# State-space stage with twenty projection products between its eight steps

**Profile.** The page is one execution under the profiler, slowest core; times in us unless marked ns, Lnnn a source line. Parts: engine busy times, 40 slices in busy tenths (PEclk is TensorE's granted clock), DMA queues, the critical chain, the costliest instruction groups (busy, mean ns, idle before and its releaser), DMA issues.

```text
span 3360.7 us, 25348 instructions
## 1 busy us (share of the span) xinstructions
PE 2921.7 (87%) x8611; PEld 1469.9 (44%) x8611; DVE 1142.2 (34%) x2228; ACT 561.5 (17%) x1144; POOL 214.5 (6%) x205
## 2 busy tenths in 40 slices
PE   7755998879999999989996699999883999999994
PEld 4322444434444444555554444444443444444442
DVE  4897412453341001455555510131442111111113
ACT  1100002103341001433333300001310000000000
POOL 3233000120000000000000000000002000000001
PEclk9877999899999999999997799999895999999997
DMA  4000200112130000100001041121044699999987
GB/s 126 26 0 0 107 0 25 51 63 56 29 103 25 19 22 19 38 20 20 19 0 51 1 156 50 63 75 63 0 163 145 218 333 331 335 344 334 333 326 288
DMA packets 182590, 367.70 MB, mean 109 GB/s; under 512 B 10500, under 2 KB 55936, under 8 KB 182496
## 3 DMA queue, kind: packets, MB, share of 16 engines
q1 hardware_dynamic: 166960, 315.54, 26.8%
q0 software_dynamic: 10928, 34.21, 2.9%
q10 hardware_dynamic: 4608, 16.78, 1.2%
HBM read 320.86 MB, written 45.65 MB: 109 GB/s over the span
## 4 chain that ended last, share of the span: by engine, by line
PE 64%; DVE 16%; issue 8%; DVEq 4%; ACT 3%; POOL 2%; DMA 2%; POOLq 1%; SPq 0%; ACTq 0%
PE psum L179 60%; DVEq L1612 4%; DVE ho_mx L1613 3%; ACT e L1456 2%; DVE wmix L1613 1%; DVE rot L1613 1%; DVE wmix L1997 1%; DVE wcos L1613 1%; PE psum L941 1%; PE psum L1252 1%; POOLq L644 1%; DVE qkv L1613 1%; POOL xr L645 1%; DVE gr L1613 1%; DVE qkv L1968 0%
## 5 line engine op out<-in xcount | busy, mean ns | idle before, releaser
L179 PE MATMUL psum<-regA,ring 128*128 128x512 f32 x1536 | 668.4, 595 | 10.7 <-issue 5.1
L179 PE MATMUL psum<-ring,regA 128*128 128x384 f32 (+1 forms) x1280 | 460.1, 515 | 16.8 <-ACT qkv L1415 15.1
L179 PEld LDWEIGHTS psum<-regA,ring 128*128 128x128 f32 x1536 | 291.8, 191 | 380.8 <-issue 380.8
L179 PE MATMUL psum<-slots,xgT 128*128 128x512 f32 x1024 | 448.5, 596 | 1.4 <-DVE xgT L2194 1.4
L179 PEld LDWEIGHTS psum<-ring,regA 128*128 128x128 f32 x1280 | 241.5, 193 | 211.4 <-issue 69.4
L179 PEld LDWEIGHTS psum<-slots,xgT 128*128 128x128 f32 x1024 | 193.4, 191 | 233.7 <-issue 231.8
L179 PE MATMUL psum<-slots,aT 128*128 128x512 f32 x512 | 225.1, 592 | 0.9 <-DVE aT L2208 0.9
L179 PE MATMUL psum<-regB,ring 128*128 128x512 f32 x512 | 222.3, 592 | 0.0
L2194 DVE TENSOR_TENSOR xgT<-psum,cols 128x1024 f32<-128x1024 f32 x32 | 39.2, 1225 | 471.1 <-PE psum L1252 417.2
L179 PEld LDWEIGHTS psum<-regB,ring 128*128 128x128 f32 x512 | 97.3, 190 | 122.5 <-issue 122.5
L179 PEld LDWEIGHTS psum<-slots,aT 128*128 128x128 f32 x512 | 94.9, 190 | 108.7 <-issue 108.7
(11 more groups left out here) (469 smaller groups left out, 2664.8 us busy)
## 6 DMA issues: line engine op xcount, KB each, us to landing
slots<-in_w_gate_up_dram SPq DMA_DIRECT2D x64, 2048.0 KB, 14.9
slots<-in_w_down_dram SPq DMA_DIRECT2D x32, 2048.0 KB, 9.9
ring<-in_w_in_dram SPq DMA_DIRECT2D x40, 512.0 KB, 6.0
ring<-in_w_in_dram SPq DMA_DIRECT2D x9, 2048.0 KB
y_scratch<-ys ACTq DMA_DIRECT2D x32, 512.0 KB, 8.5
x_scratch<-xr SPq DMA_DIRECT2D x24, 512.0 KB, 2.6
ring<-in_w_out_dram SPq DMA_DIRECT2D x4, 2048.0 KB
xr<-x_scratch SPq DMA_DIRECT2D x16, 512.0 KB, 4.0
```

The costliest lines, as they stand in the source:

```text
L179: last = nc.tensor.matmul(o, l, r, start=(n == 0), stop=(n == len(terms) - 1))
```

**Starting point.**

| What | Before |
|---|---|
| Device time, median of 3 (lowest to highest) | 3360.11 us (3359.46 to 3360.26) |
| Span of the profiled execution | 3360.7 us |
| PE busy, whole span | 2921.7 us (87%) |
| DVE busy, whole span | 1142.2 us (34%) |
| ACT busy, POOL busy, whole span | 561.5 us (17%), 214.5 us (6%) |
| 200 to 250 us: PE, DVE, ACT busy | 30.32, 48.08, 1.06 us of 50 |
| 200 to 250 us: POOL busy, records | 18.50 us, 8 |
| 200 to 250 us: granted clock of PE | 0.76 |
| 450 to 500 us: PE, DVE busy, granted clock | 50.00, 7.09 us of 50, 1.00 |

**Task.**

```python
z = x @ w_in                                  # 1024 x 1024 by 1024 x 2560
u_a, v_a, g_a, x_b, g_b, q_x, g_x = split(z)  # widths 512 512 512 256 256 256 256
# branch a: v_a = layer_norm(gelu(v_a)); mixed = w @ v_a + b; y_a = gelu(u_a) * mixed * silu(g_a)
# branch b: a complex state-space layer, 16 groups of 64 states over 16 channels
lam_bar = exp(lam * step)
bu = b_bar @ x_b                              # per group and position
h[t] = lam_bar * h[t-1] + bu[t]               # 1024 positions
y = gelu((c_mat @ h).real + d_skip * x_b)
y_b = y * sigmoid(y @ glu_w + glu_b) * silu(g_b)
# branch x: attention of q_x over mem @ w_k, mem @ w_v, times silu(g_x)
x = layer_norm(alpha * x + concat(y_a, y_b, y_x) @ w_out)
# second block: gated recurrence, attention, memory attention, 32 experts (not touched)
```

**Change tried.** Twenty products (g_b in four halves, q_x in four, v in eight tiles, g_x in four) are put between the steps as `filler(u)`, each with eight terms, into two halves of one psum pair; two or three of them stand between the inputs and the outputs of a step. x_b alone is projected ahead of the steps, and ahead of the turning of mem. ScalarE makes the copies and the scaled halves from which the step tables grow, and VectorE one multiply-add per half; VectorE grows the tables of step s+1 inside step s. B and C are kept as two blocks each, of which a step takes 32 rows or 32 columns, so its matmuls use 32x128 or 128x32 weights. Two of the four products of GpSimd go back in place, and all outputs share one psum pair. The constants of the later recurrence and the rotary tables are computed in steps 1 and 2, the norm of v after the last step and in place; g_x no longer follows the heads. Buffers move accordingly, and the weights of u and of the gate use slots 2 and 3.

```diff
         PARAMS = 16 * 17
+        FILL = ([("gb", n) for n in range(4)] + [("q", n) for n in range(4)] + [("v", n) for n in range(NT)]
+                + [("gx", n) for n in range(4)])
+        FILL_AT = (0, 3, 5, 8, 10, 13, 15, 18, 20)
...
-            slot_wait(sp, 1)
+                if t == 4:
+                    xs_load(2, 0, S("xb_w_full"), 16)
+                if t == NT - 1:
+                    xs_load(2, XA, slot_full[2], LOADED)
+            loads[2] += 1
+            slot_wait(sp, 3)
             for m, key in enumerate(("xa_w_k", "xa_w_v")):
-                sp.dma_start(ring[:, 1, :, XA * m:XA * (m + 1)], I[key][0].rearrange("(k p) n -> p k n", p=P)
-                             ).then_inc(slot_full[1], 16 + 16 * m)
-            loads[1] += 1
-            slot_load(sp, 0, I["w_in"][0], GM)
-            sp.wait_ge(S("branch_b"), 2)
-            slot_load(sp, 1, I["w_in"][0], 0)
-            slot_load(sp, 2, I["w_in"][0], 2 * GM)
+                sp.dma_start(ring[:, 3, :, XA * m:XA * (m + 1)], I[key][0].rearrange("(k p) n -> p k n", p=P)
+                             ).then_inc(slot_full[3], 16 + 16 * m)
+            loads[3] += 1
             slot_load(sp, 3, I["w_in"][0], 3 * GM + 2 * SSM)
+            slot_load(sp, 2, I["w_in"][0], GM)
+            sp.wait_ge(once("bt_ready"), nth("bt_ready", 1))
             for m, key in enumerate(("gm_ln_g", "gm_ln_b")):
                 sp.dma_start((gm_g, gm_b)[m], I[key][0].rearrange("h d -> (h d)").partition_broadcast(P)
                              ).then_inc(S("vectors_in"), 16)
+            slot_load(sp, 2, I["w_in"][0], 0)
+            slot_load(sp, 3, I["w_in"][0], 2 * GM)
+            sp.wait_ge(S("branch_b"), 2)
             slot_load(sp, 0, I["w_out"][0], 0)
             slot_load(sp, 1, I["w_out"][0], HALF)
...
-                for n, (tab, g) in enumerate(((c, re), (sn, im), (sn, re), (c, im))):
-                    if s:
+                for n, (o, tab, g) in enumerate(((hbuf[0], c, re), (hbuf[1], sn, im), (re, sn, re), (im, c, im))):
+                    if s and n < 2:
                         pool.wait_ge(S("h_used"), 4 * (s - 1) + n + 1)
-                    nc.gpsimd.tensor_tensor(hbuf[n], tab, g, ALU.mult).then_inc(S("h_ready"), 1)
+                    nc.gpsimd.tensor_tensor(o, tab, g, ALU.mult).then_inc(S("h_ready"), 1)
 
 
             pool.wait_ge(S("vectors_in"), 32 + 32)
...
-            nc.tensor.transpose(pair[3][:, 0:P], rows, ident).then_inc(once("cols_turned"), 1)
-
-            slot_ready(pe, 0)
...
+            pe.wait_ge(S("xt_copied_v"), NT)
+            pe.wait_ge(S("xt_copied_a"), NT)
+            for f in range(2):
+                if f == 1:
+                    pe.wait_ge(once("cols_ready"), nth("cols_ready", 1))
+                for c in range(2):
+                    last = products(pair[2 + f][:, c * HALF:(c + 1) * HALF],
+                                    [(ring[:, 2, k, f * P:(f + 1) * P], regA[:, k, c * HALF:(c + 1) * HALF])
+                                     for k in range(KT)])
+                last.then_inc(S("xs_ready"), 1)
+            for t in (NT, NT + 1):
+                turn_input(t)
...
-                for s in range(ST):
-                    last = nc.tensor.transpose(pair[m][:, s * P:(s + 1) * P], blockB[:, s, m], ident)
-                last.then_inc(once("bt_turned"), 1)
+            for f in range(2):
+                for m in range(2):
+                    last = nc.tensor.transpose(pair[1][:, HALF + (2 * f + m) * P:HALF + (2 * f + m + 1) * P],
+                                               blockB[:, f, m], ident)
+            last.then_inc(once("bt_turned"), 1)
 
             def state_input(s):
+                j, f = s % 4, s // 4
                 if s == 0:
-                    pe.wait_ge(once("bt_ready"), nth("bt_ready", 2))
+                    pe.wait_ge(once("bt_ready"), nth("bt_ready", 1))
                     pe.wait_ge(once("ct_ready"), nth("ct_ready", 2))
+                    pe.wait_ge(once("kv_taken"), nth("kv_taken", 1))
                 else:
                     pe.wait_ge(S("bx_taken"), s)
                 for m in range(2):
                     for c in range(2):
-                        last = nc.tensor.matmul(pair[m][:, c * HALF:(c + 1) * HALF], BT[:, s, m],
-                                                xb[:, s // 4, c * HALF:(c + 1) * HALF], start=True, stop=True)
+                        last = nc.tensor.matmul(pair[m][:, c * HALF:(c + 1) * HALF], BT[32 * j:32 * j + 32, f, m],
+                                                xb[32 * j:32 * j + 32, f, c * HALF:(c + 1) * HALF],
+                                                start=True, stop=True)
                 last.then_inc(S("bx_ready"), 1)
+
+            def filler(u):
+                kind, n = FILL[u]
+                if u >= 2:
+                    pe.wait_ge(S(f"fill_taken{u % 2}"), u // 2)
+                o = pair[3][:, (u % 2) * HALF:(u % 2 + 1) * HALF]
+                c = n % 2
+                if kind == "gb":
+                    if n == 0:
+                        slot_ready(pe, 2)
+                    terms = [(ring[:, 2, k, XA + (n // 2) * P:XA + (n // 2 + 1) * P], regA[:, k, c * HALF:(c + 1) * HALF])
+                             for k in range(KT)]
+                elif kind == "v":
+                    if n == 0:
+                        slot_ready(pe, 2)
+                    terms = [(regA[:, k, n * P:(n + 1) * P], ring[:, 2, k]) for k in range(KT)]
+                else:
+                    if n == 0 and kind == "q":
+                        slot_ready(pe, 3)
+                    f = n // 2 + 2 * (kind == "gx")
+                    terms = [(ring[:, 3, k, f * P:(f + 1) * P], regA[:, k, c * HALF:(c + 1) * HALF]) for k in range(KT)]
+                products(o, terms).then_inc(S("fill_ready"), 1)
+                if (kind, n) in (("gb", 3), ("v", NT - 1)):
+                    slot_done(pe, 2)
+                elif (kind, n) == ("gx", 3):
+                    slot_done(pe, 3)
 
             state_input(0)
             for s in range(ST):
-                f = s // 4
+                j, f = s % 4, s // 4
                 if s + 1 < ST:
                     state_input(s + 1)
-                for n, w in enumerate((0, 1, 2, 2)):
+                for u in range(FILL_AT[s], FILL_AT[s + 1]):
+                    filler(u)
+                if s == 4:
+                    pe.wait_ge(S("yd_ready"), 1)
+                re, im = gr[s % 2], gi[s % 2]
+                for n, (w, h_) in enumerate(((0, hbuf[0]), (1, hbuf[1]), (2, re), (2, im))):
                     pe.wait_ge(S("h_ready"), 4 * s + n + 1)
                     for c in range(2):
-                        last = nc.tensor.matmul(pair[2 + f][:, c * HALF:(c + 1) * HALF], CT[:, s, w],
-                                                hbuf[n][:, c * HALF:(c + 1) * HALF],
-                                                start=(s % 4 == 0 and n == 0), stop=(s % 4 == 3 and n == 3))
+                        last = nc.tensor.matmul(pair[2][32 * j:32 * j + 32, c * HALF:(c + 1) * HALF],
+                                                CT[:, f, w, 32 * j:32 * j + 32], h_[:, c * HALF:(c + 1) * HALF],
+                                                start=(n == 0), stop=(n == 3))
                     last.then_inc(S("h_used"), 1)
 
-            pe.wait_ge(S("yb_ready"), 2)
-            pe.wait_ge(S("gm_in"), 32)
-            for f in range(2):
-                for c in range(2):
-                    last = products(pair[f][:, c * HALF:(c + 1) * HALF],
-                                    [(glu_w[:, k, f * P:(f + 1) * P], yb[:, k, c * HALF:(c + 1) * HALF]) for k in range(2)])
-                last.then_inc(S("glu_ready"), 1)
-
-
-            slot_ready(pe, 0)
-            for t in range(NT):
-                if t >= 2:
-                    pe.wait_ge(S("vg_ready"), t - 1)
-                else:
-                    pe.wait_ge(S("glu_tanh"), t + 1)
-                products(pair[t % 2][:, 0:HALF], [(regA[:, k, t * P:(t + 1) * P], ring[:, 0, k]) for k in range(KT)]
...
+            def glu():
+                pe.wait_ge(S("yb_ready"), 2)
+                pe.wait_ge(S("gm_in"), 32)
+                for f in range(2):
+                    o = pair[3 - f]
+                    if f == 0:
+                        pe.wait_ge(S("fill_taken0"), len(FILL) // 2)
+                        pe.wait_ge(S("fill_taken1"), len(FILL) // 2)
+                    for c in range(2):
+                        last = products(o[:, c * HALF:(c + 1) * HALF],
+                                        [(glu_w[:, k, f * P:(f + 1) * P], yb[:, k, c * HALF:(c + 1) * HALF]) for k in range(2)])
+                    last.then_inc(S("glu_ready"), 1)
+
...
-                    elif n < 2:
-                        pe.wait_ge(S("vg_ready"), NT)
+                    elif n == 0:
+                        pe.wait_ge(S("bx_taken"), ST)
                     elif n == 2:
```

(260 more changed lines are left out.)

172 lines of the change are left out of this document (70 added, 102 removed).

**After the run.** Change in run time: -2.5%.

| What | Before | After |
|---|---|---|
| Device time, median of 4 (lowest to highest) | 3359.78 us (3359.15 to 3360.26) | 3277.82 us (3274.34 to 3280.30) |
| Ratio after to before, 95% interval | | 0.9752 (0.9739 to 0.9766) |
| Span of the profiled execution | 3360.7 us | 3272.6 us |
| DVE, ACT busy, whole span | 1142.2, 561.5 us | 1098.1, 585.9 us |
| First scores of the attention over the memory | 566.1 us | 481.1 us |

What follows compares the result with a forecast made beforehand. VectorE bounds the steps before, TensorE after: start near 90 us, 217 of steps, 19 + 5 of waits and constants, then 110 + 7 + 7 + 4 + 4 put attention near 463 instead of 564 us; 3259 us, 3236 to 3284 (8 in 10).

Steps and rivals of the forecast that it cites:

- the limit moves to TensorE: Eight state-space steps: with fillers a step asks 27.5 us of TensorE against some 16 to 20 us of the other engines' loop.
- The start: Opening products: only 27.5 of 55 us stand ahead of the steps, first inputs consumed near 90 instead of 124 us.
- The wait in step 4: Outputs of step 4 wait for the first y, made behind the scans of step 5: TensorE stands about 19 us.
- The constants in steps 1 and 2: Constants moved into steps 1 and 2, whose short scalings on VectorE meet GpSimd: 5 us added.
- The last weight slot: Behind the steps: the slot is freed only when the last filler ends, 4 us added.
- the granted clock: Rival: a granted clock that stays low costs up to 60 us, kernel still faster; no chance of its own given.
- The way to slower: Steps: in-order queues serialize, 27.5 + 16 + 9 us per step, 420 in all, ending near 3435 us; slower 0.03.
- The stretch from the first inputs consumed to the last outputs: Eight steps: about 217 us, plus about 19 us for the wait in step 4 and 5 for the moved constants.
- what follows the steps: Before attention: 110 us of u and gate products, 7 mixing, 7 GLU, 4 hand-over, 4 for the last weight slot.

**Why the prediction was right, and where its sum was short.**

**The main cause.** The kernel is 82 us faster because TensorE is kept busy with products that used to stand behind and ahead of the eight state-space steps. With these 20 products taken out of the gaps and put into the last step, all else left as changed, the kernel took 3336.5 instead of 3277.8 us, 59 us more, and the last outputs came 61.5 us later. What is left there is 26 us against the kernel before beside it. Most of it fits the gap of the last step, which the products still fill in that run: in the kernel before, TensorE waited 17.0 us ahead of the last outputs. It is not the length of the steps: without products between them they took 25.5 us on average, against 25.9 before the change. A plain one took only 20.4 us, but two carried moved constants (31.3 us each) and one the wait for y (29.2 us).

**That the limit moves to TensorE** was forecast and is shown. The work of a step was put at 27.5 us on average on TensorE and 16 to 20 us on the other engines' loop; the working given for it, 25.9 less 8 to 10, makes 16 to 18. The plain loop measured 20.4 us with no products between the steps. With them the steps without a pause take 24.5 us (two products) and 31.4 (three): 3.6 for the inputs, 6.9 to 7 for each product and for the outputs. Two other parts of the change bring nothing clear of the noise of their own in this order of work. With the step tables on VectorE alone again the time was 3277.9 us. With g_b projected ahead of the steps again, so that they start 24.6 us later, it was 3273.7 us. The smaller blocks of B and C, the shared psum pair and the products in place on GpSimd were not taken back alone. One reading of the kernel before was loose: of the 53.7 us that TensorE stood ahead of the inputs, 51.6 were on VectorE and 2.1 on ScalarE.

**The start.** VectorE was forecast to have read the inputs of the first step near 90 us; it was 91.2.

**The wait in step 4** (steps are counted from 0) was forecast at 19 us of idle TensorE: the outputs of step 4 need the psum pair that the first half of y is read from, and VectorE makes this half only behind the scans of step 5. It was 18.0 us, with 1.7 us of low clock behind it. With the half made one step earlier the kernel took 3253.2 us, 24.6 less, of which 21.7 stand in the steps.

**The constants in steps 1 and 2** were put at 5 us together: right in mechanism, too small. A copy of 128x40 and a scaling of 128x8 took 2.1 and 2.3 us beside GpSimd, and two multiply-adds of 128x512 ahead of them 2.9 and 2.8 instead of 0.75, which was not foreseen. TensorE then stood 6.1 us behind step 1 and ran 6.1 us longer at low clock: 12.2. With the recurrence constants behind the norm of v it was 3268.6 us, 9.2 less. The constants are not alone in this pause: VectorE had also waited for the last g_b product of step 0, and where g_b stood ahead of the steps the pause was 1.7 us with the constants in place. Those in step 2 cost nothing on TensorE's path, behind three fillers.

**The last weight slot** was put at 4 us: the u product of the first head waited 0.95 us.

**The step that failed is the one that was not in the sum: the granted clock.** The eight steps were put at 217 us, all at 2.4 GHz; a low clock stood only in a rival, as up to 60 us. The profile granted 0.50 behind the pause ahead of the inputs of step 1 (8 records in 7.2 us instead of 3.7), as much behind the one of step 1, and 0.68 behind step 4: with a dip inside unbroken work, 16.0 us in all. The stretch from the first inputs consumed to the last outputs was forecast at 241 us and took 261.3: 221 of work at full clock (4 more than the sum had), 24.1 of pauses (24 forecast) and 16.0 of low clock. The start was 1 us late, and what follows the steps took 126.5 instead of 132 us. So the heads ended at 479 instead of 463 us. These 16 us, out of 19 between the forecast 3259 and the measured 3277.8 us, are as much as the low clock cost; the other misses nearly cancel. The Trainium skill, "TensorE: Matmul & The Clock Gate", section "HAM oscillation", describes this: waits let the array fall back to the half clock, and the next work starts slow each time. The trace agrees for the pauses of 8.9, 6.1 and 18.0 us. The range of 3236 to 3284 us held the time; the point was 19 us low.

**The way to slower**, that fillers, VectorE and GpSimd run one after another in each step (about 52 us a step), did not come: the mean length of a step is 261.3/8 = 32.7 us with all pauses, since the inputs of the next step are issued ahead of the fillers and the scans and GpSimd's products run beside them.

**What was left on the table.** With the half of y made in step 4 and the constants moved, both at once, the kernel took 3247.3 us: 30.5 us less than the changed kernel, with nothing over 1 us left of TensorE's pauses in the steps but the 8.9 us ahead of the inputs of step 1.

**What to carry to other kernels.**

Where an in-order engine idles between steps set by other engines, put independent work there, and then price the step anew as the largest of the engines' sums: what relieves the engine that no longer sets it is worth nothing until the order changes (tables on VectorE or on ScalarE: the same 3278 us). Walk every wait between the engines through the new order once, since one buffer handed over a step late cost 18 us here. Add to every remaining pause of TensorE the slow start behind it, from 1.5 to 6.5 us in the runs with products between the steps. It does not follow the length of the pause: 6.5 us behind 8.9, 6.1 behind 6.1, and 1.7 behind 18.0.

**What the runs showed of the hardware.**

- A VectorE multiply-add of 128x512 with two tensors in SBUF took 2.89 us beside a GpSimd multiply and 0.75 us without one; GpSimd's own multiply of 128x1024 took 2.80 instead of 2.35 us. The rotations that read psum took 1.22 us and the statistics of 128x128 0.22 us each, beside GpSimd or not. The Trainium skill, "SBUF — State Buffer", section "Who interferes with whom", says that a VectorE instruction with two SBUF inputs contends with a GpSimd instruction that reads SBUF; the trace agrees. In the kernel before, the four VectorE instructions that met GpSimd were small ones, which then took 2.2 to 2.4 us each, and the multiply-adds of 128x512 came behind it at 0.75 us.
- The granted clock also dips inside unbroken work: the same 16 records took 7.13 or 8.83 us. In the steps this came up to twice per run, at about 1.7 us each time. The runs do not show why.
- Matrices with 32 rows or 32 columns save no time on the array: eight records of inputs took 3.7 us with 128x128 weights before and 3.7 us with 32x128 weights after, at full clock. Keeping B and C as fewer blocks did save turning them: two times 16 records in 1.9 us each before, two times 4 in 0.6 us each after.
